# Two chunks instead of three between the keys and k^T h in a retention prefix on TensorE

## The diff under test

The lag of G.

In the loop over the prefix, G of chunk c - 2 stands behind the keys of chunk c, where it was G of chunk c - 3. Two G instead of three are left for behind the loop.

```diff
@@ -58,7 +58,7 @@
 WO_SLOTS = (0, 8, 1, 2, 3, 9, 0, 1)
 NHS = 8
 NPE = 2
-GLAG = 3
+GLAG = 2
```

## The computation

```python
SEQ, RET_CHUNK, RET_HEADS, RET_QK_DIM, RET_V_DIM = 8192, 128, 4, 64, 128
k = rotate_pairs(k, cos, sin) * (RET_QK_DIM ** -0.5)
...
kv_chunk = jnp.einsum('bnmhd,bnmhe,hm->bnhde', k, v, k_dec).astype(jnp.float32)

def step(state, kv):
    return state * chunk_decay[None, :, None, None] + kv, state
...
o_cross = jnp.einsum('bnchd,bnhde,hc->bnche', q, prev, q_dec)
```

## Baseline

| | us |
|---|---|
| median of 3 runs | 598.3 (597.08 to 600.33) |
| the profiled execution | 595.77 |
| its span, slowest core (core 5) | 593.8 |
| spans of the odd cores | 592.7 to 593.8 |
| spans of the even cores | 584.1 to 585.1 |
| TensorE busy, slowest core | 547.1 (92%) |
| VectorE busy | 470.7 (79%) |
| ScalarE busy | 330.0 (56%) |
| GpSimd busy | 212.8 (36%) |

### Profiler output for the unedited kernel

One profiled execution on the slowest core, in us unless ns is written; L12 is line 12 of the kernel. 1 busy time (PEld: TensorE's weight loads), 2 busy tenths in 40 slices (PEclk: granted clock), 3 DMA queues, 4 the chain that ended last, 5 costly groups with the idle time before them and its releaser, 6 DMA issues.

```text
span 593.8 us, 15400 instructions; the slowest of 8 cores (584.1 to 593.8 us)
## 1 busy us (share of the span) xinstructions
PE 547.1 (92%) x4769; PEld 330.3 (56%) x4769; DVE 470.7 (79%) x951; ACT 330.0 (56%) x586; POOL 212.8 (36%) x273
## 2 busy tenths in 40 slices
PE   0389988889999999999999999999999999999984
PEld 0266665656555555555555555555555555555541
DVE  1198999657788888888888888888888888888786
ACT  3448777276855555555555555555555555555442
POOL 1488876123422222232323333333333333333221
PEclk9989999999999999999999999999999999999999
DMA  3999999458656666555766555875666675664232
GB/s 115 284 327 367 341 382 386 160 130 240 130 137 132 143 143 141 139 140 108 146 138 141 136 136 135 131 140 129 136 144 142 144 144 143 142 143 108 72 72 107
DMA packets 115863, 99.05 MB, mean 167 GB/s; under 512 B 95040, under 2 KB 95424, under 8 KB 115776
## 3 DMA queue, kind: packets, MB, share of 16 engines
q1 hardware_dynamic: 115776, 97.98, 63.6%
HBM read 59.42 MB, written 15.73 MB: 127 GB/s over the span
## 4 chain that ended last, share of the span: by engine, by line
PE 82%; DVE 7%; issue 5%; POOL 2%; SPq 2%; DMA 1%; ACT 1%; DVEq 0%; POOLq 0%; ACTq 0%
PE ps L520 39%; PE ps L714 16%; PE ps L527 12%; PE ps L744 3%; PE ps L670 2%; PE ps L549 2%; PE ps L506 1%; DMA xs<-x_all 1%; PE ps L754 1%; PE ps L684 1%; PE ps L687 1%; PE ps L638 1%; PE ps L698 1%; DVE PT L1145 1%; DVE rotu L1138 1%
## 5 line engine op out<-in xcount | busy, mean ns | idle before, releaser
L520 PE MATMUL ps<-Wa,hT 128*128 128x512 bf16 (+2 forms) x896 | 145.8, 317 | 0.4 <-ACT PT L959 0.4
L1486 POOL TENSOR_TENSOR gns<-gns,neghalf 128x4 f32<-128x4 f32 x30 | 30.6, 1018 | 288.6 <-DVE gns L1215 288.6
L520 PE MATMUL ps<-Wb,hT 128*128 128x512 bf16 x480 | 108.7, 379 | 0.6 <-DVE yy L1290 0.6
L714 PE MATMUL ps<-Wo,mixT 128*128 128x512 bf16 x464 | 104.9, 379 | 0.0
L520 PEld LDWEIGHTS ps<-Wa,hT 128*128 128x128 bf16 x896 | 75.8, 98 | 51.8 <-issue 0.6
L1480 POOL TENSOR_SCALAR_AFFINE_SELECT PT<-PT 128x1024 bf16<-128x1024 bf16 x60 | 78.5, 1330 | 18.3 <-ACT PT L959 18.1
L959 ACT ACTIVATE PT<-ps,negC 128x1024 bf16<-128x1024 f32 x60 | 63.6, 1111 | 27.6 <-PE ps L744 27.6
L936 ACT ACTIVATE gate<-ps 128x512 f32<-128x512 f32 x60 | 35.8, 598 | 73.6 <-PE ps L520 73.5
L905 ACT ACTIVATE junk<-xs 128x1025 bf16<-128x1025 f32 x64 | 67.4, 1053 | 16.6 <-DMA xs<-x_all 15.5
L520 PEld LDWEIGHTS ps<-Wb,hT 128*128 128x128 bf16 x480 | 45.7, 98 | 50.4 <-issue 1.1
L714 PEld LDWEIGHTS ps<-Wo,mixT 128*128 128x128 bf16 x464 | 44.2, 98 | 47.9
(11 more groups left out here) (135 smaller groups left out, 898.6 us busy)
## 6 DMA issues: line engine op xcount, KB each, us to landing
xs<-x_all SPq DMA_DIRECT2D x64, 512.0 KB, 10.5
out<-yy SPq DMA_DIRECT2D x29, 512.0 KB, 3.1
wstage<-w_all SPq DMA_DIRECT2D x18, 512.0 KB, 9.4
tb<-tabs SPq DMA_DIRECT2D x30, 256.0 KB, 4.8
Wo<-w_all SPq DMA_DIRECT2D x10, 512.0 KB, 13.2
yy<-w_all SPq DMA_DIRECT2D x2, 512.0 KB, 5.5
gate<-cs_pre SPq DMA_DIRECT2D x1, 576.0 KB, 17.9
gate<-cs_pre SPq DMA_DIRECT2D x1, 512.0 KB, 6.5
```

Source lines behind the costliest of these rows:

```text
L520: t = e.matmul(dst, lhsT=hT3[h][:, kb * 128:(kb + 1) * 128], rhs=W[:, kb, w0:w0 + n], start=(kb == 0), stop=(kb == 7))
L714: t = e.matmul(bank[(BK_O0, BK_O1)[half]], lhsT=mixT[m % 2][:, kb * 128:(kb + 1) * 128], rhs=Wo[:, kb, half * 512:(half + 1) * 512], start ...
```

## Forecast, written ahead of the run

In the odd cores' prefix VectorE was taken as fullest (14.13 of 15 us), TensorE close behind (13.91). Adding 8.6 us, a little for slowed rotations, less at most 0.86, gave about 9 us: 607.3 us, range 602 to 611.5.

## Timing with the edit

The edit cost 2.0% of the run time.

| | before | after |
|---|---|---|
| median, us | 597.69 | 610.63 |
| ratio after to before | | 1.0197 (95% interval 1.0167 to 1.0227) |
| profiled execution, us | 595.77 | 608.34 |
| its span on the slowest core (core 5), us | 593.8 | 606.4 |
| spans of the odd cores, us | 592.7 to 593.8 | 605.1 to 606.4 |

What follows compares the result with a forecast made beforehand.

Steps and rivals of the forecast that it cites:

- Where the loss would fall: Odd cores set the end, 593.8 us against about 585; only they have the prefix, and its loss reaches the end.
- The ring: Prefix: rotation, G of the even chunk, transposes and keys wait on each other in turn, 4.96 us per pair of chunks.
- The term that was mis-sized: Eight of 16 prefix intervals, without casts of weights or last rows, each grow 1.08 us: 8.6 us in all.
- The interval of before: Before the change, rotations end 3.88 us apart when VectorE has a backlog, read from 99.63 to 103.51 us.
- The longer rotations: A little more time where a rotation is slowed, with a last step of 1.25 us instead of 0.42; no total given.
- The intervals with casts or rows: Six prefix intervals with casts of weights and two with the last rows: VectorE mostly covers the wait, nothing added.
- The shorter tail: Behind the prefix loop one G less stands, which takes off at most 0.86 us.
- The other way out: Rotation usually ready or waits in slack; earlier G frees row buffers, shortens tail: 597.4 us; faster 0.06, within 0.5% 0.11.

## Review

### Why the prediction was right in its mechanism and short in its size

In what follows a rotation is VectorE's four steps on the keys of two chunks, G of a chunk is TensorE's product of its rotated keys with its rows, and an interval is the time from the end of one rotation to the end of the next, on core 5.

The main cause: with G two chunks behind, TensorE comes to G of an even chunk while the rotation that it needs is still running, and the transposes and keys of the next rotation stand behind it on TensorE. With G of the even chunks alone put back to three chunks behind, the kernel took 596.01 us, 0.999 of before (0.997 to 1.001); with G of the odd chunks alone put back it still took 606.22 us, 1.015 of before. The change itself is 1.0197 of before (1.0167 to 1.0227), 610.63 us.

- **Where the loss would fall.** The prediction said that only the odd cores have the prefix and that what it loses reaches the end. Right: the work behind the prefix of core 5 took 475.36 us before and 475.40 after, and it began 12.58 us later; the span grew by 12.6.
- **The ring.** The prediction said that rotation, G, transposes and keys would run one behind the other, 4.96 us for a pair of chunks. Right: of the eight intervals without casts or rows on VectorE, the two in which no member was longer measured 4.89 and 4.96 us, and the others were longer. G's waits for rotations rose from 2.0 to 16.3 us. One count was off: between the keys of a rotation and the G of its even chunk the prediction put one transpose and one key product, but G of an odd chunk stands there too, 2.18 us in all; the wait in the bare ring was 0.43 us.
- **The term that was mis-sized.** The prediction took these eight intervals at 1.08 us more each, 8.6 us in all, and needed some more from slowed rotations, for which it gave no size, to come to about 9. They measured 12.59 us more: 31.56 before, 44.15 after, or 5.52 each. Over the 8 x 4.96 = 39.68 us of the bare ring lie 4.47 us. Two things make them up. In four intervals the rotation took 2.33 to 2.87 us instead of 2.15, together 1.83 us more. In two others, 5.95 and 6.62 us long, TensorE ran at its lower clock: 2.65 us more.
- **The interval of before.** The prediction took 3.88 us as the interval in which VectorE has a backlog. That reading is wrong: VectorE waited 0.32 us for keys inside it. With nothing to wait for, in the interval ahead of it, rotations ended 3.26 us apart, at 96.37 and 99.63:

```profile
95.95 0.42 DVE L1145 TENSOR_TENSOR PT<-rotw,rotu 128x256 bf16<-128x256 f32 x1
96.29 1.28 DVE L1127 COPY hT<-ps 128x1024 bf16<-128x1024 bf16 x2
97.49 0.68 DVE L1138 TENSOR_TENSOR rotu<-ps,tb 128x512 f32<-128x512 f32 x1
98.09 0.68 DVE L1140 TENSOR_TENSOR rotw<-ps,tb 128x512 f32<-128x512 f32 x1
98.87 0.43 DVE L1144 TENSOR_TENSOR PT<-rotu,rotw 128x256 bf16<-128x256 f32 x1
99.21 0.42 DVE L1145 TENSOR_TENSOR PT<-rotw,rotu 128x256 bf16<-128x256 f32 x1
```

That 3.88 lies so near the mean of the eight, 3.94, is luck: they ran from 3.26 to 4.79 us, as some held slowed rotations and others waits. All 16 intervals of before have a mean of 5.15 us, so the bare ring is no longer than they are on average. What the rows show it take away are the short intervals in which VectorE caught up what the casts had held up: the eight went from 3.94 to 5.52 us on average, while the other eight, 6.35 us before, took 6.54.
- **The clock.** The prediction did not have it at all. TensorE stood still for 4.05 and for 2.97 us waiting for a rotation that came behind casts of weights; behind each wait the mean granted clock of 5 us was 0.66, and the keys took 1.91 and 1.90 us instead of 1.04, so part of that stretch ran at 1.2 instead of 2.4 GHz. Behind the first wait the keys were 0.87 us longer and began 0.12 us later behind the transposes, which is the 0.99 us that the interval of 5.95 has over the ring. With both waits filled by products of zeros the granted clock stayed at 1.00 and the two intervals took 5.35 and 5.66 us; they gave back 1.56 us and not 2.65, as the rotation took 2.55 and 2.86 us there. Under "HAM oscillation — how this bites in real kernels" in the page "TensorE: Matmul & The Clock Gate", the Trainium skill says that idle gaps in mid-kernel bring the slow clock back, and that the work behind them then starts slow; the trace agrees, with 1.91 us for the keys behind the 4.05 us of idle time.
- **The longer rotations.** The prediction allowed only "a little more" for them. The last two steps of a rotation take 0.43 and 0.42 us, but 0.72 and 0.83 in the one that starts at 89.34 us after the change, while GpSimd makes tables from 90.56 to 91.93. The first two steps, which read the keys from PSUM, took 0.69 and 0.68 there as elsewhere:

```profile
90.56 1.37 POOL L1464 TENSOR_TENSOR tb<-gate,dk 128x256 f32<-128x256 f32 x2
90.73 0.72 DVE L1144 TENSOR_TENSOR PT<-rotu,rotw 128x256 bf16<-128x256 f32 x1
91.38 0.83 DVE L1145 TENSOR_TENSOR PT<-rotw,rotu 128x256 bf16<-128x256 f32 x1
```

The Trainium skill says under "Who interferes with whom" in the page "SBUF — State Buffer" that a VectorE instruction with two SBUF inputs contends with a GpSimd instruction that reads SBUF. The trace agrees: only the steps with both inputs in SBUF are longer, 0.83 us against 0.42. The cause was not tried by an experiment of its own.
- **The intervals with casts or rows.** The prediction said that VectorE mostly covers the wait there. Nearly right: those eight took 50.82 us before and 52.32 after, 1.5 us more where it had 0.
- **The shorter tail.** One G less behind the loop was put at 0.86 us at most. Right: 3.65 us from the last rotation to the work behind the prefix became 2.79.
- **The other way out.** That the rotation is usually ready, and early G only frees buffers sooner, does not hold: G waited 14 times. VectorE was busy for 75.65 us in the prefix both before and after, and with the even chunks' G put back the loss was gone; so the order cost the time, and not more work.

What stays open: by how much early G of the odd chunks changes the time when the even chunks' G is early as well, since 1.015 (1.011 to 1.0189) and 1.0197 (1.0167 to 1.0227) overlap.

### What to carry to other kernels

When one step of a pipeline is moved nearer to its source, ask first what stands behind it on the same engine: if the producer's next input is among that work, the wait turns into a ring, and its period cannot fall below the sum of all members and hand-overs (4.96 us here), however full each engine was before. Compare that sum with the shortest intervals of before and not with their mean (3.26 and 5.15 us here): the ring forbids the catching up. A lag counts in units of the producer: here the rotation serves two chunks at a time, so a lag of two left the even chunk one turn of TensorE's loop (one G, transposes and keys, 2.18 us) for a rotation of 2.15 us with hand-overs of 0.32 and 0.15, while the odd chunk lost nothing at that lag as long as the even one had three. Price such a wait also by what an idle TensorE does next, since it may come back at half its clock.

### What the runs showed of the hardware

With the change the granted clock fell behind idle times of 4.05 and 2.97 us on TensorE in this prefix (a mean of 0.66 over 5 us behind each), and did not fall behind one of 1.89 us (the next G, transposes and keys took 1.02, 0.61 and 1.04 us). With G of the odd chunks alone put back it fell behind an idle time of 2.10 us, to a mean of 0.66 from 62 to 67 us, with 1.37 us for the next G and 1.91 for the next keys. Products of a zero matrix in the idle time held it at 1.00. With the change the intervals behind the two falls were 0.99 and 1.66 us longer than the ring of 4.96 us on core 5, in a stretch where every member of the ring counts.
